# Seventeen instead of fifteen gate/up blocks by seven products, with the low parts at the border in a new order

## The edit

`PLAIN` goes from 7 to 5, so `FAST` goes from 15 to 17. Which hidden blocks lie in which buffer stays as it was (`OWN_A` = 7, `OWN_B` = 15). VectorE's and ScalarE's normalisation, sums and operand parts move to earlier plain blocks. The low parts of S1, S4 and A22 leave the plain blocks' tables and stand at the border between the weights' low parts; the first two fast blocks' low parts are put in the order of the products, and each wait counts up to the one that it needs (`low_at`) instead of up to the end of a group. TensorE's wait for all seven operands before the first product is gone.

```diff
-PLAIN = 7
+PLAIN = 5
 FAST = FB - PLAIN
+OWN_A = 7
+OWN_B = FB - OWN_A
...
+LOWS = ("A11", "A12", "S2", "S3", "pair0", "three0", "S1", "pair1", "b22_0", "S4", "three1", "t4_0", "A22", "b22_1", "t4_1")
+KINDS = ("pair", "three", "b22", "t4")
+
+
+def low_at(f, w, kind):
+    if w >= 2:
+        return weight_at(f, w) + KINDS.index(kind) + 1
+    name = {("b22", 0): "S4", ("t4", 0): "A22"}.get((kind, w), kind + ("" if kind in ("pair", "three") else "_") + str(w))
+    return operand_at(f) + LOWS.index(name) + 1
...
 # TensorE, period(n); the waits of b22 and t4 and of the loads change in the same way
-                        pe.wait_ge(ev("w_lo"), weight_at(i_ffn, n) + 1)
+                        pe.wait_ge(ev("w_lo"), low_at(i_ffn, n, "pair"))
...
-                        pe.wait_ge(ev("w_lo"), weight_at(i_ffn, n) + 2)
+                        pe.wait_ge(ev("w_lo"), low_at(i_ffn, n, "three"))
...
+                        if n == 0:
+                            pe.wait_ge(ev("w_lo"), operand_at(i_ffn) + LOWS.index("S1") + 1)
                         one_product(n, "p5", 4 + n % 2, False)
 
-                pe.wait_ge(ev("w_lo"), operand_at(i_ffn) + 7)
                 pe.wait_ge(up_free, up.g0 + PLAIN + 1)
...
 # ScalarE, beside(n, s)
-                    for j in {(0, 1): (0, 1), (1, 0): (2, 3), (1, 1): (4,), (2, 0): (5, 6), (2, 1): (7,)}.get((n, s), ()):
+                    for j in {(0, 1): (0, 1), (1, 0): (2, 3), (1, 1): (4, 5), (2, 0): (6, 7)}.get((n, s), ()):
                         normed(j)
-                    for which in {(3, 1): (A11, A12), (4, 0): (S2, S3), (4, 1): (S1, S4), (5, 0): (A22,)}.get((n, s), ()):
+                    for which in {(2, 1): (A11, A12), (3, 0): (S2, S3), (3, 1): (S1, S4, A22)}.get((n, s), ()):
                         operand(which)
...
 # VectorE, beside(i, s)
-                    for j in {(0, 1): (0, 1), (1, 0): (2, 3), (1, 1): (4,), (2, 0): (5, 6), (2, 1): (7,)}.get((i, s), ()):
+                    for j in {(0, 1): (0, 1), (1, 0): (2, 3), (1, 1): (4, 5), (2, 0): (6, 7)}.get((i, s), ()):
                         normed(j)
-                    if i == 3:
-                        operand_sums(s)
-                    for which in {(4, 0): (A11, A12), (4, 1): (S2, S3), (5, 0): (S1, S4), (5, 1): (A22,)}.get((i, s), ()):
+                    for part in {(2, 1): (0,), (3, 0): (1,)}.get((i, s), ()):
+                        operand_sums(part)
+                    for which in {(3, 0): (A11, A12), (3, 1): (S2, S3)}.get((i, s), ()):
                         operand_low(which)
 
                 for i in range(PLAIN):
...
                     if i == PLAIN - 1:
                         low_three(0)
+                        operand_low(S1)
                     up_half(i)
...
                 dve.wait_ge(wslot_free, up.n1 + 2)
+                weight_sums(1)
+                low_pair(1)
+                gate_one(0)
                 low_b22(0)
+                operand_low(S4)
+                low_three(1)
                 low_t4(0)
-                for n in range(FAST + 1):
+                operand_low(A22)
+                low_b22(1)
+                low_t4(1)
+                for n in range(1, FAST + 1):
```

More of the change, by code:

```diff
@@ L245, in build_program @@
             ("under_x", [P, KB, T], F32), ("wa", [P, 16, HALF], F32R), ("under_gap", [P, 6 * KMAX * P - 16 * HALF], F32),
-            ("h_b", [P, FAST, T], F32R), ("under_gap_b", [P, 2 * KB * 2 * WIDE - FAST * T - HALF], F32), ("wx", [P, HALF], F32R))
+            ("h_b", [P, OWN_B, T], F32R), ("under_gap_b", [P, 2 * KB * 2 * WIDE - OWN_B * T - HALF], F32), ("wx", [P, HALF], F32R))
         under_x2, wa_f, under_gap2, h_b_f, under_gap_b2, wx_f = region(
             ("under_x2", [P, KB, T], F32), ("wa_f", [P, 16, HALF], F32), ("under_gap2", [P, 6 * KMAX * P - 16 * HALF], F32),
-            ("h_b_f", [P, FAST, T], F32), ("under_gap_b2", [P, 2 * KB * 2 * WIDE - FAST * T - HALF], F32), ("wx_f", [P, HALF], F32))
+            ("h_b_f", [P, OWN_B, T], F32), ("under_gap_b2", [P, 2 * KB * 2 * WIDE - OWN_B * T - HALF], F32), ("wx_f", [P, HALF], F32))
         x, raw, wh, wl, xh_all, xl_all, lnw = [ctx.enter_context(nc.sbuf_tensor(n, s, d)) for n, s, d in dense]
@@ L267, in build_program @@
         xo, we, h_a, lnr, gate_sc, up_sc = region(
-            ("xo", [P, 7, 2, KH * TH], F32R), ("we", [P, 11, HALF], F32R), ("h_a", [P, PLAIN, T], F32R), ("lnr", [P, T], F32),
+            ("xo", [P, 7, 2, KH * TH], F32R), ("we", [P, 11, HALF], F32R), ("h_a", [P, OWN_A, T], F32R), ("lnr", [P, T], F32),
             ("gate_sc", [P, 2, 2], F32), ("up_sc", [P, 2], F32))
         xo_f, we_f, h_a_f = region(
-            ("xo_f", [P, 7, 2, KH * TH], F32), ("we_f", [P, 11, HALF], F32), ("h_a_f", [P, PLAIN, T], F32))
+            ("xo_f", [P, 7, 2, KH * TH], F32), ("we_f", [P, 11, HALF], F32), ("h_a_f", [P, OWN_A, T], F32))
         hh, = region(("hh", [P, FB, T], F32R))
@@ L334, in hidden_of @@
             if plain:
-                return h_a_f[:, j, :] if j < PLAIN else h_b_f[:, j - PLAIN, :]
-            return h_a[:, j, :] if j < PLAIN else h_b[:, j - PLAIN, :]
+                return h_a_f[:, j, :] if j < OWN_A else h_b_f[:, j - OWN_A, :]
+            return h_a[:, j, :] if j < OWN_A else h_b[:, j - OWN_A, :]
         def corner_of(which):
@@ L654, in ffn @@
                     sp.wait_ge(ev("w_prod"), products_done(layer, w - 2, "p2"))
-                    sp.wait_ge(ev("w_lo"), weight_at(layer, w - 2) + 4)
+                    sp.wait_ge(ev("w_lo"), low_at(layer, w - 2, "t4"))
                     load(w, weight_low(w, "b11", plain=True), 0, 0)
@@ L658, in ffn @@
                     load(w, raw_b12(w), 1, 0)
-                    sp.wait_ge(ev("w_lo"), weight_at(layer, w - 1) + 3)
+                    sp.wait_ge(ev("w_lo"), low_at(layer, w - 1, "b22"))
                     load(w, raw_b22(w), 1, 1)
@@ L1071, in period @@
                     if n >= 1:
-                        pe.wait_ge(ev("w_lo"), weight_at(i_ffn, n - 1) + 3)
+                        pe.wait_ge(ev("w_lo"), low_at(i_ffn, n - 1, "b22"))
                         pe.wait_ge(ev("w_taken"), taken(i_ffn, n - 1, "third"))
@@ L1079, in period @@
                     if n >= 1:
-                        pe.wait_ge(ev("w_lo"), weight_at(i_ffn, n - 1) + 4)
+                        pe.wait_ge(ev("w_lo"), low_at(i_ffn, n - 1, "t4"))
                         pe.wait_ge(ev("w_formed"), formed(i_ffn, n - 1, "up2"))
@@ L2846, in low_t4 @@
                     if w == 1:
-                        dve.wait_ge(ev("w_lo"), weight_at(i_ffn, w) + 3)
+                        dve.wait_ge(ev("w_lo"), low_at(i_ffn, w, "b22"))
                     V.tensor_tensor(weight_low(w, "t4"), raw_t4(w), weight_high(w, "t4").bitcast(F32), ALU.subtract
@@ L2862, in hidden_one @@
                     dve.wait_ge(ev("w_taken"), taken(i_ffn, w, "gated1"))
-                    V.scalar_tensor_tensor(h_b_f[:, w, 0:TH], ps[:, 4 + w % 2, 0:TH], 1.0 / ALPHA, g1_buf, ALU.mult, ALU.mult
+                    V.scalar_tensor_tensor(hidden_of(PLAIN + w, plain=True)[:, 0:TH], ps[:, 4 + w % 2, 0:TH], 1.0 / ALPHA, g1_buf, ALU.mult, ALU.mult
                                            ).then_inc(ev("w_formed"), 1)
@@ L2881, in hidden_two @@
                     dve.wait_ge(ev("w_formed"), formed(i_ffn, w, "up2"))
-                    V.scalar_tensor_tensor(h_b_f[:, w, TH:T], c22_buf, 1.0 / ALPHA, g2_buf, ALU.mult, ALU.mult
+                    V.scalar_tensor_tensor(hidden_of(PLAIN + w, plain=True)[:, TH:T], c22_buf, 1.0 / ALPHA, g2_buf, ALU.mult, ALU.mult
                                            ).then_inc(ev("w_formed"), 1)
```

## The program it belongs to

```python
def swiglu(x, w_gu, w_down):
    gu = x @ w_gu                       # 1024 -> 2 * 2816
    return (jax.nn.silu(gu[..., :D_FF]) * gu[..., D_FF:]) @ w_down
...
x = layer_norm(ALPHA * x + h, P['ln_g'][i, 0], P['ln_b'][i, 0])
x = layer_norm(ALPHA * x + swiglu(x, P['ffn_w_gu'][i], P['ffn_w_down'][i]),
               P['ln_g'][i, 1], P['ln_b'][i, 1])
```

## Baseline

| | value |
|---|---|
| measured, median of 3 | 1709.32 us |
| profiled execution | 1713.0 us, span 1711.2 us |
| TensorE matmul busy | 1581.6 us, 92% |
| VectorE busy | 1012.1 us, 59% |
| ScalarE busy | 730.1 us, 43% |
| GpSimd busy | 398.3 us, 23% |
| matmuls of the seven products (L1054), layer 0 | 314.8 us to about 485.6 us |

### Profiler output for the unedited kernel

How to read it: one execution, slowest core, us unless ns; L and a number is a source line. 1 busy time by engine, 2 the same in 40 slices (tenths; PEclk the granted TensorE clock), 3 DMA queues, 4 the chain that set the end, 5 groups by cost and what they waited for, 6 DMA issues and landing times.

```text
span 1711.2 us, 44464 instructions
## 1 busy us (share of the span) xinstructions
PE 1581.6 (92%) x19184; PEld 1462.1 (85%) x19184; DVE 1012.1 (59%) x1489; ACT 730.1 (43%) x1297; POOL 398.3 (23%) x242
## 2 busy tenths in 40 slices
PE   6989999999999978999878888888899999999997
PEld 5976999999999976899856666666699999999996
DVE  2146688887762357623365565553478887775325
ACT  3257254454541234233454455443434454454114
POOL 3335420000033321223422232221241000003330
PEclk9999999999999999999978999899999999999999
DMA  6710233333232223322201111111322332322221
GB/s 194 201 35 17 78 114 105 91 89 100 75 102 75 78 66 97 105 63 74 64 16 33 29 29 35 26 31 26 106 86 75 104 95 87 100 84 85 85 68 56
DMA packets 286344, 131.67 MB, mean 77 GB/s; under 512 B 99323, under 2 KB 283180, under 8 KB 286004
## 3 DMA queue, kind: packets, MB, share of 16 engines
q1 hardware_dynamic: 281794, 121.67, 25.8%
q10 hardware_dynamic: 4370, 7.34, 1.2%
HBM read 116.86 MB, written 12.64 MB: 76 GB/s over the span
## 4 chain that ended last, share of the span: by engine, by line
PE 65%; issue 19%; DVE 5%; ACT 4%; POOL 4%; DMA 1%; SPq 0%; POOLq 0%; DVEq 0%; ACTq 0%
PE ps L962 26%; PE ps L1054 19%; POOL wl L790 4%; PE ps L1397 2%; PE ps L1387 2%; ACT S L2171 1%; PE ps L1351 1%; PE ps L1510 1%; PE ps L1305 1%; DVE xl_all L2598 1%; DVE mf L3080 1%; PE ps L1489 1%; DMA cst<-in_constants 1%; PE ps L1599 1%; PE ps L1535 1%
## 5 line engine op out<-in xcount | busy, mean ns | idle before, releaser
L790 POOL TENSOR_TENSOR wl<-raw,wh 128x1024 fp32r<-128x1024 f32 (+1 forms) x92 | 265.3, 2885 | 953.2 <-ACT wh L1797 945.9
L1797 ACT CAST wh<-raw 128x1024 fp32r<-128x1024 f32 (+1 forms) x112 | 127.3, 1139 | 434.4 <-PE ps L962 419.6
L962 PE MATMUL ps<-xh_all,wh 128*128 128x288 f32 (+1 forms) x1120 | 247.7, 303 | 16.9 <-DVE xl_all L3065 4.0
L962 PE MATMUL ps<-xh_all,wl 128*128 128x288 f32 (+1 forms) x1120 | 242.3, 298 | 0.0
L962 PE MATMUL ps<-xl_all,wh 128*128 128x288 f32 (+1 forms) x1120 | 241.8, 297 | 0.0
L1054 PE MATMUL ps<-xo,wa 128*128 128x288 f32 x1432 | 215.0, 295 | 1.2 <-ACT lnw L1974 1.2
L962 PEld LDWEIGHTS ps<-xh_all,wh 128*128 128x128 f32 x1120 | 182.8, 191 | 26.6 <-issue 6.2
L1054 PEld LDWEIGHTS ps<-xo,wa 128*128 128x128 f32 x1432 | 200.0, 188 | 1.6 <-issue 1.6
L962 PEld LDWEIGHTS ps<-xl_all,wh 128*128 128x128 f32 x1120 | 182.0, 191 | 0.0
L962 PEld LDWEIGHTS ps<-xh_all,wl 128*128 128x128 f32 x1120 | 181.3, 190 | 0.0
L1054 PE MATMUL ps<-xo,we 128*128 128x288 f32 x1024 | 154.9, 295 | 2.8 <-ACT lnw L1968 2.5
(11 more groups left out here) (466 smaller groups left out, 3088.0 us busy)
## 6 DMA issues: line engine op xcount, KB each, us to landing
raw<-in_ffn_w_down SPq DMA_DIRECT2D x32, 704.0 KB, 4.4
raw<-in_ffn_w_gu SPq DMA_DIRECT2D x28, 512.0 KB, 3.7
raw<-in_rwkv_w_rkv SPq DMA_DIRECT2D x24, 512.0 KB, 3.7
we_f<-in_ffn_w_gu SPq DMA_DIRECT2D x34, 256.0 KB, 3.2
wa_f<-in_ffn_w_gu SPq DMA_DIRECT2D x32, 256.0 KB, 3.2
lnw<-in_ffn_w_gu SPq DMA_DIRECT2D x28, 256.0 KB, 3.8
lnr<-in_ffn_w_gu SPq DMA_DIRECT2D x26, 256.0 KB, 2.8
raw<-in_attn_w_qkv SPq DMA_DIRECT2D x24, 256.0 KB, 3.6
```

Of the source, the lines that this page charges most:

```text
L790: nc.gpsimd.tensor_tensor(wl[:, s, 0:ph.kb, :], raw[:, s, 0:ph.kb, :], wh[:, s, 0:ph.kb, :].bitcast(F32), ALU.subtract).then_inc(raw_free, 1)
L962: out = mm(ps[:, 2 * a + b, 0:n], w[:, s, k, :], o[:, k, b, 0:n] if wide else (hidden_of(k0 + k) if o is h_a else o[:, k0 + k, :])[:, t0:t ...
L1797: nc.scalar.copy(wh[:, s, 0:ph.kb, :], raw[:, s, 0:ph.kb, :]).then_inc(hi_done, 1)
```

## A guess before measuring

TensorE bounds the kernel where the change acts, but VectorE sets the pace at the border; 6.4 us of TensorE time saved against 5.2 us of new waiting nets about 1.2 us, so 1708 us, range 1703.5 to 1712.

## Timing with the edit

The edit cost 0.64% of the run time.

The kernel after the change takes 1720.71 us (median of 5, 1718.87 to 1725.16) against 1708.93 us on the same chip. The ratio is 1.0064, with a 95% interval from 1.0033 to 1.0096: slower, where no measurable change was forecast.

The account below looks back on a forecast made before the run.

Parts of the forecast that it names:

- no measurable change: Whole kernel: 1708 us forecast; chance of staying within 0.2% 0.57, faster 0.30, slower 0.13.
- the gain: Two plain blocks become seven-product blocks in each of two layers: 4 x 12 x 0.133 = 6.4 us of TensorE time go.
- the first wait: At the border, VectorE reaches the last up half late: about 2.6 us of new waiting per layer, 5.2 us in all.
- VectorE's backlog: First half of the fourth block: 8.1 us of work in 6.4; with extra normalisation, next up half about 2.5 us late.
- S1's low part: At the border, before the last up half: it adds 1.3 us of VectorE work.
- give back 1.2 us: At the border: taking the b22 and t4 low parts behind the weight sums returns 1.2 us.
- One link: Before the weight sums: a load waits for the late up half, and the sums start 3.5 us behind it.
- the sum: Whole kernel: 6.4 us of TensorE time saved, 5.2 us of new waiting, net about 1.2 us.
- Held-up sums of the third block: At the border: S4 and A22 low parts, 1.3 us each, may delay the third block's sums by 2 us a layer.
- the unlikely way to 1712 us: Slower case, chance 0.13: S4 and A22 low parts delay the third block's sums; about 1712 us.

## Afterwards

### Why the prediction was wrong

**The main cause.** The change moves the low part of t4 (a sum of the first seven-product block's weights) to a later place and makes the loads of the third block wait for it and for the low part of A22 (a corner of x) behind it. The first of these loads starts 16.2 us behind the first seven-product matmul instead of 4.2, the last 17.8 instead of 10.8, and the third block's sums begin at 22.4 us instead of 13.7. VectorE and ScalarE work in order and stand at those sums until the loads land; the second block's outputs stand behind them, and TensorE waits 3.65 us and then works at the halved clock. With t4's low part moved up and the loads waiting for it alone, that wait fell to 0.32 us and the stretch of seven-product blocks from 204.4 to 197.7 us, 6.7 of the 7.65 us that a layer had lost; the whole time's ratio to the kernel before fell from 1.0064 to 1.0032. With the old seven plain blocks and the new order alone, a layer loses 7.2 to 8.0 us all the same, and the time rises by the ratio 1.0092. The new count alone, in the old order, costs 2.4 us in layer 0 and 3.6 in layer 1, ratio 1.0039.

**What was right: the gain.** The prediction took 1.6 us per exchanged block, 6.4 us in all. A plain block measures 12.95 us (25.89 / 2), and a seven-product block before the change 11.25 us (170.82 less 2.1 us of waits, by 15): 1.7 us, 6.8 in all.

**What was right: the first wait.** The prediction said that VectorE's backlog (8.1 us of work in a half block of 6.4) and S1's low part would make the last up half 3.8 us late, and that putting the low parts of b22 and t4 behind the weight sums would give back 1.2 us: 2.6 us of new waiting a layer. VectorE took 8.0 us for that half block. The last up half ended 6.5 us behind the first seven-product matmul instead of 3.0, and the wait was 3.75 us instead of 0.25, 3.5 more; the old wait of 1.26 us behind it was gone. That is 2.2 us more together. One link was not as told: a load was to hold up the first weight sums, and they began with no idle time before them, because VectorE still had low parts to make. That they came 3.6 us behind the up half ahead of them (280.88 to 284.46), near the 3.5 us of the prediction, is luck.

**The step that failed: the sum ended at the first wait.** It counted what the new order gives back there (1.2 us) and not what the same move takes from the loads that t4's low part lets go. Held-up sums of the third block stood in the prediction, as the unlikely way to 1712 us, with 2 us a layer and for the time that the low parts of S4 and A22 take, not for late loads. They came 8.7 us later, and the wait of TensorE that follows from it is 3.65 us. It comes before the third block's first product, because `gate_one` of the second block stands behind the third block's sums in VectorE's program.

**The term that was missing: the clock.** The sum took every matmul at 0.133 us. Behind each of the two waits the granted clock was 0.50 (1.2 GHz) while TensorE was busy without a gap, and 36 matmuls took 7.61 and 7.40 us instead of 4.8. That is 2.8 and 2.6 us, 5.4 us a layer, more than the 3.4 us that the exchange of two blocks gains there. With spare matmuls in the second wait the clock stayed at 1.00 in both layers, and the work behind the wait in layer 0 took 2.2 us less, so it was the idle time that brought the clock down. The Trainium skill's page "TensorE: Matmul & The Clock Gate" (Part 1) calls the gate binary, 1.2 or 2.4 GHz; the rows agree, with 0.50 and 1.00 in all stretches but those that hold a change.

**The balance of a layer.** The stretch grew by 33.5 us. Two more blocks are 22.5 us; waits grew from 2.1 to 8.0 us, 5.9 more; the slow clock costs 5.4 us. Together that is 33.8 us, within 0.3 us of what was measured. Against 25.9 us of plain blocks 7.65 us are lost. The costs don't add up freely: with VectorE relieved of about 3 us ahead of the last up half, the first wait fell to 1.28 us, and the second grew to 4.36 us, because its end hangs on the loads. The stretch shrank by 3.7 us, to 200.7 us.

**What stays open.** With the late up half and the held-back loads both removed, and part of the operand work left out for it, the stretch was 195.0 us and the time level with the kernel before (ratio 1.0003, 0.9986 to 1.0020). So the exchange was worth 1.7 us in layer 0 and 1.3 in layer 1 at best here; waits of 1.31 us, twice, hold much of the rest. Whole times don't follow the stretches closely: with t4's low part moved up the stretches give 13 us back and the ratio some 5. Stages that the change doesn't touch moved by several microseconds between profiled executions; that was not followed.

### What to carry to other kernels

When waits are re-sorted, follow each increment to all who wait for it: the product that reads a low part profits from a later place for its neighbours, while the load that reuses the buffer pays. In engines that work in order, one late load also stops the outputs of the blocks that stand behind it in the program. Count a wait of TensorE of 3 to 4 us with what follows it, here 1.5 to 2.8 us at the halved clock, and look for it in the matmul count and the granted clock, since the busy share says 100%.

### What the runs showed of the hardware

At the border, after idle times of 1.13 to 1.69 us between products the granted clock stayed at 1.00. With idle times of 3.28, 3.65, 3.75, 3.76, 4.02 and 4.36 us it fell to 0.50, in some cases within the idle time and in others only when work had begun again: with t4's low part moved up it was still 1.00 for the first 0.95 us behind 3.76 us of waiting. It came back to 1.00 some 3 to 6 us after work had begun again, with TensorE busy throughout. The same 36 matmuls behind the same wait took 7.61 us to the next one in one execution (3.75 us of waiting) and 6.39 us in another (3.76 us), so the price of one such wait varied by more than a microsecond.
